# Down projection of the second MLP by pairs of output tiles, with seven block products for eight on 24 of 32 activation tiles

## What was changed

The first and the last group of four hidden tiles of the last down projection stay as they were. The 24 tiles between are taken in three groups of eight. In each group, 1024 hidden rows by 1024 tokens, four pairs of output tiles are made by seven block products each: M11, N1, N2, M21, N3, M22, N4, every one of 12 matmuls into one PSUM bank. The activation sides of these products are seven blocks per group: three are quarters of the hidden activations as they are, and four are sums, which VectorE makes during the up projection (`down_sums`) and which go to a new scratch. The blocks of a group are loaded and cut once and serve its four pairs. The weight sides are one whole tile (WA), one half tile (WD) and four sums (W1 to W4), which GpSimd makes. They are cut again for each of the twelve pairs. VectorE combines the seven products and adds them into X by eleven half-width operations a pair. The weights are laid out on the host for this order.

```diff
+GROUP_PAIRS = 4
+DPAIRS = 3 * GROUP_PAIRS
+M11, N1, N2, M21, N3, M22, N4 = range(PRODUCTS)
+W1, W2, WA, W3, W4, WD = range(BLOCKS)
...
+        B_AT = {M11: RB + 32 * KB, N1: RH + 16 * KB, N2: RH + 48 * KB, M21: RH, N3: RH + 32 * KB, M22: RB, N4: RB + 16 * KB}
+        B_HI = [at(f"B_HI{b}", [P, 4, HALF], F32R, B_AT[b]) for b in range(PRODUCTS)]
+        B_LO = [at(f"B_LO{b}", [P, 4, HALF], F32R, B_AT[b] + 8 * KB) for b in range(PRODUCTS)]
+        B_RAW = [at(f"B_RAW{b}", [P, 4, HALF], F32, B_AT[b] + 8 * KB) for b in range(PRODUCTS)]
+        D_SUM = [at(f"D_SUM{n}", [P, 4, P], F32, RB + 48 * KB + 2 * KB * n) for n in range(4)]
+        D_RAW = [RAW, at("D_RAW1", [P, 2, 1024], F32, RB + 56 * KB)]
+        D_KEPT, D_PART = [at(f"D_KEPT{n}", [P, HALF], F32, RC + 2 * KB * n) for n in range(2)]
...
+        D_PLACE = {WA: (0, 0), W1: (1, 0), W2: (1, 1), W3: (2, 0), W4: (2, 1), WD: (3, 0)}
+        D_READ = {W1: 2, W2: 3, WA: 4, W3: 5, W4: 6, WD: 7}
+        SUM_MADE = {W1: 1, W3: 2, W2: 3, W4: 4}
+        D_BANK = {M11: 4, N1: 5, N2: 6, M21: 7, N3: 0, M22: 1, N4: 6}
...
                 def store(p, order, f, c, half):
-                    tile = (p * 2 + 4 + f).v
+                    if m < 2 or p.c >= DPAIRS:
+                        to = HIDD[(p * 2 + 4 + f).v, :, half_of(half)]
+                    elif c == 1:
+                        return
+                    else:
+                        to = BD[(p + DPAIRS * {0: M11, 2: M21, 3: M22}[c]).v]
                     if order is not None:
                         sp.wait_ge(sem["h_made"], count_of(m, p, 4, order + 1).v)
-                    sp.dma_start(HIDD[tile, :, half_of(half)], HS[p % 2][:, c, :]
-                                 ).then_inc(sem[f"hs_out{p % 2}"], 16)
+                    sp.dma_start(to, HS[p % 2][:, c, :]).then_inc(sem[f"hs_out{p % 2}"], 16)
...
+            def down_pairs(store):
+                r, s, t0, u0 = MLPS[2]
+                p, h = Count(PAIRS - 1), 1
+                def load_block(b, g):
+                    a = DPAIRS * b + GROUP_PAIRS * g
+                    sp.dma_start(B_RAW[b][:], BD[a:a + GROUP_PAIRS].rearrange("j p s -> p j s")
+                                 ).then_inc(sem[f"b_in{b}"], 16)
+                def load_weights(q):
+                    a = t0 + T_D + 2 * q
+                    sp.dma_start(D_RAW[q % 2][:], wt[a:a + 2].rearrange("f p c -> p f c")
+                                 ).then_inc(sem[f"d_in{q % 2}"], 16)
+                sp.wait_ge(sem["product"], count_of(2, p, PRODUCTS, 1).v)
+                for b in range(2):
+                    sp.wait_ge(sem[f"pl_out{b}"], 64 * 3)
+                sp.dma_start(HRAWX[:], HIDD[0:4].rearrange("j p s -> p j s")).then_inc(sem["hr_in0"], 16)
+                store(p, 0, 0, 0, 0)
+                load_raw(sp, Count(t0 + UPS + 2))
+                sp.wait_ge(sem["hr_in0"], 64 * h + 16)
+                sp.dma_start(X[:, 0:4, :], XD[:, 0:4, :]).then_inc(sem["xm_lo"], 16)
+                load_raw(sp, Count(t0 + UPS + 3))
+                store(p, 2, 0, 1, 1)
+                sp.wait_ge(sem["hid_lo"], UPS * h + 4)
+                sp.dma_start(X[:, 4:8, :], XD[:, 4:8, :]).then_inc(sem["xm_hi"], 16)
+                store(p, 3, 1, 2, 0)
+                store(p, None, 1, 3, 1)
+                for b in range(2):
+                    sp.wait_ge(sem[f"hs_out{b}"], 64 * (PAIRS // 2) * 2 + 64 * 6)
+                sp.wait_ge(sem["td_out"], 16 * 3 * DPAIRS)
+                sp.wait_ge(sem["product"], count_of(2, p, PRODUCTS, 7).v)
+                load_block(M11, 0)
+                load_block(N1, 0)
+                sp.wait_ge(sem["w_lo"], tiles_cut(Count(t0 + UPS + 3)).v)
+                load_weights(0)
+                load_block(N2, 0)
+                sp.wait_ge(sem["hs_out0"], 64 * (PAIRS // 2) * 3)
+                load_block(M21, 0)
+                sp.wait_ge(sem["hs_out1"], 64 * (PAIRS // 2) * 3)
+                load_block(N3, 0)
+                load_weights(1)
+                sp.wait_ge(sem["acc_full"], u0 + 12)
+                load_block(M22, 0)
+                load_block(N4, 0)
+                for q in range(DPAIRS):
+                    g, j = divmod(q, GROUP_PAIRS)
+                    if q + 2 < DPAIRS:
+                        sp.wait_ge(sem["d_lo"], BLOCKS * (q + 1))
+                        load_weights(q + 2)
...
+                    if j == GROUP_PAIRS - 1 and q < DPAIRS - 1:
+                        for n, b in enumerate((M11, N1, N2, M21, N3, M22, N4)):
+                            sp.wait_ge(sem["d_prod"], PRODUCTS * q + n + 1)
+                            load_block(b, g + 1)
...
+                sp.wait_ge(sem["d_prod"], PRODUCTS * (DPAIRS - 1) + 2)
+                sp.dma_start(HRAW[1][:], HIDD[UPS - 4:UPS].rearrange("j p s -> p j s")).then_inc(sem["hr_in1"], 16)
+                load_raw(sp, Count(t0 + UPS + 6))
+                load_raw(sp, Count(t0 + UPS + 7))
...
+            for q in range(DPAIRS):
+                s1, s3, s2, s4 = (d[:] for d in D_SUM)
+                pool.wait_ge(sem[f"d_in{q % 2}"], 16 * (q // 2) + 16)
+                if q:
+                    pool.wait_ge(sem["d_lo"], BLOCKS * (q - 1) + W1 + 1)
+                pool.tensor_tensor(s1, d_raw(q, 1, 0), d_raw(q, 1, 1), ALU.add).then_inc(sem["d_sum"], 1)
+                if q:
+                    pool.wait_ge(sem["d_lo"], BLOCKS * (q - 1) + W3 + 1)
+                pool.tensor_tensor(s3, d_raw(q, 0, 0), d_raw(q, 1, 0), ALU.subtract).then_inc(sem["d_sum"], 1)
+                pool.wait_ge(sem["d_sum"], 4 * q + 1)
+                pool.tensor_tensor(s2, s1, d_raw(q, 0, 0), ALU.subtract).then_inc(sem["d_sum"], 1)
+                pool.wait_ge(sem["d_sum"], 4 * q + 3)
+                if q:
+                    pool.wait_ge(sem["d_lo"], BLOCKS * (q - 1) + W4 + 1)
+                pool.tensor_tensor(s4, d_raw(q, 0, 1), s2, ALU.subtract).then_inc(sem["d_sum"], 1)
...
+                    if m == 2 and not first:
+                        act.wait_ge(sem["td_made"], (p * 4 - 4).v)
...
+            def down_pairs(hid_hi):
+                r, s, t0, u0 = MLPS[2]
+                def b_hi(b, g):
+                    act.wait_ge(sem[f"b_in{b}"], 16 * g + 16)
+                    act.activation(B_HI[b][:], B_RAW[b][:], ACT.Copy).then_inc(sem["b_hi"], 1)
+                def d_hi(q, b):
+                    if q == 0:
+                        act.wait_ge(sem["acc_full"], u0 + 6 + 2 * D_PLACE[b][0])
+                    else:
+                        act.wait_ge(sem["d_prod"], PRODUCTS * (q - 1) + D_READ[b])
+                    if b in (WA, WD):
+                        act.wait_ge(sem[f"d_in{q % 2}"], 16 * (q // 2) + 16)
+                    else:
+                        act.wait_ge(sem["d_sum"], 4 * q + SUM_MADE[b])
+                    act.activation(d_place(W_HI, b), d_source(q, b), ACT.Copy).then_inc(sem["d_hi"], 1)
+                def keep_first(q):
+                    act.wait_ge(sem["d_prod"], PRODUCTS * q + 1)
+                    if q:
+                        act.wait_ge(sem["d_add"], 11 * (q - 1) + 9)
+                    else:
+                        act.wait_ge(sem["td_out"], 16 * 3 * DPAIRS)
+                        act.wait_ge(sem["hs_out1"], 64 * (PAIRS // 2) * 2 + 64 * 6)
+                    act.activation(D_KEPT[:], PS[:, D_BANK[M11], :], ACT.Copy).then_inc(sem["d_kept"], 1)
+                cut_hi(act, Count(t0 + UPS + AHEAD))
+                b_hi(M11, 0)
+                b_hi(N1, 0)
+                b_hi(N2, 0)
+                d_hi(0, W1)
+                d_hi(0, W2)
+                d_hi(0, WA)
+                b_hi(M21, 0)
+                b_hi(N3, 0)
+                d_hi(0, W3)
+                d_hi(0, W4)
...
+                    d_hi(q, WD)
+                    keep_first(q)
+                    if j == 0 and g:
+                        b_hi(M21, g)
+                    if last:
+                        break
+                    d_hi(q + 1, W1)
+                    if j == 0 and g:
+                        b_hi(N3, g)
+                    d_hi(q + 1, W2)
+                    if j == 0:
+                        b_hi(M22, g)
+                    d_hi(q + 1, WA)
+                    if refill:
+                        b_hi(M11, g + 1)
+                    if j == 0:
+                        b_hi(N4, g)
+                    d_hi(q + 1, W3)
+                    if refill:
+                        b_hi(N1, g + 1)
+                    d_hi(q + 1, W4)
+                    if refill:
+                        b_hi(N2, g + 1)
...
+                def down_sums(p, x):
+                    c11, c12, c21, c22 = (HS[x][:, c, :] for c in range(4))
+                    dve.wait_ge(sem["h_made"], count_of(m, p, 4, 4).v)
+                    if p.i is not None or p.c:
+                        dve.wait_ge(sem[f"hs_out{1 - x}"], ((p - 1) // 2 * 64 + 64 * (PAIRS // 2) * m + 64).v
```

(196 more changed lines are left out.)

35 lines of the change are left out of this document (32 added, 3 removed).

## The program it belongs to

```python
h = _modulate(_rmsnorm(x, norm_g[layer, 1]), sh2, sc2)
y = jnp.square(jax.nn.relu(h @ mlp_w_up[layer])) @ mlp_w_down[layer]
x = x + g2[:, None, :] * y
```

## Baseline

| | us |
|---|---|
| median of 3 runs | 2570.92 (2570.24 to 2571.94) |
| profiled execution, its own time | 2572.84 |
| span of its profile | 2571.1 |
| PE busy | 2513.3 (98%) |
| DVE busy | 1583.1 (62%) |
| ACT busy | 995.7 (39%) |
| POOL busy | 148.9 (6%) |

### One profiled run, no edit

How to read it: one execution, slowest core, us unless ns; L and a number is a source line. 1 busy time by engine, 2 the same in 40 slices (tenths; PEclk the granted TensorE clock), 3 DMA queues, 4 the chain that set the end, 5 groups by cost and what they waited for, 6 DMA issues and landing times.

```text
span 2571.1 us, 33672 instructions
## 1 busy us (share of the span) xinstructions
PE 2513.3 (98%) x12220; PEld 2053.6 (80%) x12220; DVE 1583.1 (62%) x1907; ACT 995.7 (39%) x1429; POOL 148.9 (6%) x155
## 2 busy tenths in 40 slices
PE   6999999999999999999999999999999999999999
PEld 4888888888888878888898887665788888888887
DVE  6878776668876666666633545777258655444442
ACT  5553343236444431111311335777236444311110
POOL 0000000000000000000000003665000000000000
PEclk9999999999999999999999999999999999999999
DMA  6335573213444475554142264654322322632311
GB/s 255 127 135 180 189 263 121 99 58 126 161 159 151 172 279 185 187 199 139 43 158 82 95 180 131 138 122 113 119 107 107 117 104 106 253 123 82 114 49 66
DMA packets 122981, 359.61 MB, mean 140 GB/s; under 512 B 12032, under 2 KB 28416, under 8 KB 118912
## 3 DMA queue, kind: packets, MB, share of 16 engines
q1 hardware_dynamic: 122880, 358.23, 41.4%
HBM read 270.10 MB, written 88.08 MB: 139 GB/s over the span
## 4 chain that ended last, share of the span: by engine, by line
PE 87%; DVE 6%; ACT 3%; DMA 2%; issue 1%; SPq 0%; ACTq 0%; DVEq 0%
PE PS L2091 25%; PE PS L2092 25%; PE PS L2093 25%; DVE KEEP L2012 2%; PE PS L2612 2%; PE PS L2597 2%; PE PS L2195 1%; PE PS L2197 1%; PE PS L2196 1%; PE PS L2577 1%; PE PS L2498 1%; ACT PS L1314 1%; PE PS L2578 1%; DVE T_RAW L1597 1%; DVE T_LO L1602 1%
## 5 line engine op out<-in xcount | busy, mean ns | idle before, releaser
L2091 PE MATMUL PS<-HID_HI,W_HI 128*128 128x512 f32 x1024 | 400.1, 391 | 5.4 <-DVE HID_LO L1648 5.0
L2093 PE MATMUL PS<-HID_HI,W_LO 128*128 128x512 f32 x1024 | 398.5, 389 | 0.0
L2092 PE MATMUL PS<-HID_LO,W_HI 128*128 128x512 f32 x1024 | 398.4, 389 | 0.0
L395 ACT ACTIVATE W_HI<-RAW 128x1024 fp32r<-128x1024 f32 x114 | 119.5, 1059 | 615.7 <-PE PS L2093 509.6
L1494 DVE SCALAR_TENSOR_TENSOR X<-PS,MODV,X 128x1024 f32<-128x1024 f32 x124 | 159.1, 1283 | 284.0 <-PE PS L2093 275.5
L2091 PE MATMUL PS<-H_HI,W_HI 128*128 128x512 f32 x700 | 277.6, 397 | 4.0 <-DVE H_LO L1438 2.8
L2093 PE MATMUL PS<-H_HI,W_LO 128*128 128x512 f32 x700 | 273.6, 391 | 0.0
L2092 PE MATMUL PS<-H_LO,W_HI 128*128 128x512 f32 x700 | 273.2, 390 | 0.0
L2091 PEld LDWEIGHTS PS<-HID_HI,W_HI 128*128 128x128 f32 x1024 | 192.2, 188 | 49.9 <-DVE HID_LO L1648 7.9
L2093 PEld LDWEIGHTS PS<-HID_HI,W_LO 128*128 128x128 f32 x1024 | 192.2, 188 | 40.0
L2092 PEld LDWEIGHTS PS<-HID_LO,W_HI 128*128 128x128 f32 x1024 | 192.2, 188 | 39.5 <-issue 0.2
(11 more groups left out here) (234 smaller groups left out, 4952.9 us busy)
## 6 DMA issues: line engine op xcount, KB each, us to landing
RAW<-in_wt SPq DMA_DIRECT2D x208, 512.0 KB, 4.0
MODRAW<-in_modw SPq DMA_DIRECT2D x96, 512.0 KB, 3.5
HRAW<-hid_scratch SPq DMA_DIRECT2D x14, 2048.0 KB, 9.1
hid_scratch<-TN SPq DMA_DIRECT2D x90, 256.0 KB, 2.2
hid_scratch<-SCR SPq DMA_DIRECT2D x84, 256.0 KB, 2.2
x_scratch<-X SPq DMA_DIRECT2D x3, 4096.0 KB, 13.8
X<-x_scratch SPq DMA_DIRECT2D x6, 2048.0 KB, 9.2
QK<-qk_scratch SPq DMA_DIRECT2D x16, 768.0 KB, 6.3
```

The costliest lines, as they stand in the source:

```text
L395: act.activation(ring_view(W_HI, n), raw_view(n), ACT.Copy).then_inc(sem["w_hi"], 1)
L2091: pe.matmul(dst, w_hi, m_hi, start=first, stop=False)
L2092: pe.matmul(dst, w_hi, m_lo, start=False, stop=False)
L2093: return pe.matmul(dst, w_lo, m_hi, start=False, stop=last)
```

## Expected

TensorE was taken to bound the kernel in the last down projection. 2571 us - 33 (matmuls) + 14 (group changes) + 4 (entry and exit) = 2556 us, range 2545 to 2568.

## On the chip

Change in run time: -0.28%.

| | before | after |
|---|---|---|
| median, us (12 runs each) | 2570.76 (2570.12 to 2573.35) | 2564.26 (2562.64 to 2566.54) |
| span of the profiled execution, us | 2571.1 | 2564.8 |
| PE busy, us | 2513.3 | 2488.6 |
| DVE busy, us | 1583.1 | 1704.8 |

The ratio is 0.9972, with a 95% interval of 0.9964 to 0.9981. The kernel is faster by 6.5 us where 15 were forecast.

The account below looks back on a forecast made before the run.

Parts of the forecast that it names:

- Saved matmuls: Last down projection, 24 of 32 activation tiles: 144 matmuls go at 0.228 us each, -32.8 us, all on the path.
- two group changes: New stage, passing to the next group: block cuts load VectorE and TensorE waits 7 us each time, +14 us.
- entry and exit: New stage's first blocks, then the last hidden group (9.1 us of load plus cuts): about 4 us of cost.
- The 7 us: TensorE waits put on each group change, where VectorE has 19 and 21 us of work in 19.1 us of TensorE.
- the half cuts at 0.68 us: VectorE in each pair: five half cuts at 0.68 us, part of 12.2 us of work per pair.
- the GpSimd sums at 1.04: GpSimd in each pair: four sums at about 1.04 us each, fitting into 19 us.
- 0.69 us for each combine: VectorE in each pair: eleven half-width combines at 0.69 us, part of 12.2 us of work per pair.
- 5 to 6 us for a block's load: New stage: each block first lands in 5 to 6 us, in time for its product 16 us later.
- busy without a gap: Last down projection before the change: TensorE has no gap at full clock, while VectorE works 21.3 us of 50.
- Up projection: 48 extra activation sums on VectorE, 0.68 us each, find enough idle time there.
- The strongest way to the other side: VectorE behind every pair, 3 us or more lost; twelve pairs plus group changes cost 50 us: 2588 us; slower given 0.07.
- GpSimd as helper: New stage: GpSimd's four sums per pair, about 1.04 us each, fit into 19 us; no cost term in the sum.

## Review

### Why the forecast had the direction right and the gain too large

**Saved matmuls: right.** The forecast was 144 matmuls of 0.228 us, 32.8 us, all on the path. The stage lost exactly 144 matmuls, and one starts every 0.227 us.

**The step that failed: the waits of TensorE that the new stage brings.** The forecast added 14 us for two group changes and 4 us for entry and exit. The trace has 18.3 and 9.3 us. Both mechanisms were the ones named, and both terms were too small, by 4.3 and 5.3 us.

**Main cause of the small gain: the block cuts on VectorE at the group changes.** The new stage goes through three groups of eight hidden tiles. When it passes to the next group, seven activation blocks are loaded and cut again while the pair products go on. VectorE is then busy for 33.3 of 33.4 us and TensorE for 26.5. With the blocks of the first group used throughout, and TensorE's matmuls all kept, both changes lost nothing, and the kernel took 2546.8 us in place of 2564.3. That is 17.5 us of the 26 given back. That run takes the loads and ScalarE's cuts away too. But five of the six gaps of a change end with a block's low cut on VectorE, which has no idle time there, and the loss goes with VectorE's work: its stretch from the first to the last block cut is 27.7 us, 25.5 without GpSimd's sums and 28.05 with the sums on VectorE, and the first change costs 8.4, 6.3 and 8.8 us. The forecast had named this mechanism. It had put 7 us on each change, and they cost 8.4 and 9.9. The 7 us were an allowance and not a sum: by the loads that the forecast gave (19 and 21 us of VectorE in two pairs of 19.1 us) VectorE falls only 2 us behind.

**What the 7 us left out.** First, VectorE and GpSimd slow each other. The forecast took the half cuts at 0.68 us and the GpSimd sums at 1.04 from stages where the two did not work side by side in this way. Here the groups of cuts took 0.87 to 1.46 us on average, those of sums 1.3 to 2.2. With the sums taken out, all half cuts were back at 0.68 us and the changes cost 6.3 and 7.7 us. That is 2.1 and 2.2 us less. The Trainium skill, "SBUF — State Buffer", section "Who interferes with whom", says that a VectorE instruction with two SBUF inputs contends with a GpSimd instruction that reads SBUF, and that one with at most one SBUF input does not, outside the modes in which VectorE uses both of its ports. The traces agree: the cuts have two SBUF inputs and slowed down, the adds with one operand in PSUM stayed at 0.69 us. Second, the clock: behind the last wait of the second change the matmuls start 0.43 us apart for 3.4 us at a granted clock of 0.50, which costs 1.6 us. Third, the forecast took 0.69 us for each combine, and the scaled adds into X, eight of a pair's eleven, take 0.75.

**Entry and exit: the terms and what they measured.** They cost 4.3 and 5.0 us. Of that, 3.3 us are half-rate stretches, for which the forecast had no term at all. The waits themselves are 2.6 and 3.3 us. In the first pair the wait is for the low cut of the last block, N4. The forecast had 5 to 6 us for a block's load, and the median was 7.7, but that is not what held it up. The last two blocks, M22 and N4, landed 5.7 and 8.0 us after issue, by about 2269 us, and then stood in the engines' queues:

```profile
2269.24 1.90 ACT L1321 ACTIVATE B_HI<-B_RAW 128x2048 fp32r<-128x2048 f32 x1
...
2272.39 1.90 ACT L1321 ACTIVATE B_HI<-B_RAW 128x2048 fp32r<-128x2048 f32 x1
```

```profile
2276.84 2.27 DVE L2064 TENSOR_TENSOR B_LO<-B_RAW,B_HI 128x2048 fp32r<-128x2048 f32 x1
```

ScalarE has no wait for either load. The low cut of N4 starts 2.6 us after its high cut has ended, behind adds and a weight cut on VectorE. No run here puts it ahead of them. At the exit, TensorE waits for an add that stands behind four cuts of 1.2 us on VectorE. With that add put ahead of the cuts the exit lost 1.3 us, and the kernel took 2561.6 us.

**A wait that the forecast did not see.** It read the old stage as busy without a gap. The trace of before has one wait in it, at 2262 us, which lost 1.9 us and is gone now. This went in the kernel's favour.

**The sum again, with measured terms:** -32.7 for the matmuls, +4.3 first pair, +18.3 changes, +5.0 exit, -1.9 for that wait. That is -7.0, against -6.3 in the spans and -6.5 in the medians. In this sum 4.9 us are the lower clock.

**Up projection: right.** The 48 extra sums on VectorE cost nothing that the traces show. From the sixteen small matmuls of the norm ahead of it, at 1912.3 us, to TensorE's first wait behind it, at 2216.0 us, the kernel before takes 303.8 us. In the kernel after the two stand at 1912.5 and 2216.3 us, also 303.8 us apart.

**The strongest way to the other side did not come.** It had VectorE behind in every pair, 3 us each. Outside the changes VectorE had time to spare and TensorE lost nothing, as from 2285 to 2340 us.

**GpSimd as helper: no gain.** The forecast let the sums fit beside the rest at no price. They save VectorE 4 x 0.68 = 2.7 us a pair and cost it 1.7. With the sums made by VectorE itself the kernel took 2563.1 us, against 2564.3; the gaps differed by 1.2 us, and a stage shifts by more than that between traces.

### What to carry to other kernels

Where an algorithm saves matmuls by adding work on another engine, compare the loads pair by pair, not over the stage: here VectorE had 30% to spare on average and none at the two places where a new block set was cut, and those two places took more than half of the gain, 18.3 of 32.7 us. For work that comes in such a burst, doubled buffers or cuts spread over the pairs before are worth a trial; neither was tried here, and whether the memory is there is open. The short operation for which TensorE waits goes ahead of the long ones in an engine's queue. At the exit this took 3.6 us of gaps away, with 2561.6 us measured against 2564.3.

### What the runs showed of the hardware that was not expected

- A wait of TensorE can have a second price. Behind single gaps that lost 2.2 to 3.8 us the matmuls started 0.43 us apart (1.2 GHz) for 3 to 5 us, which lost 1.5 to 2.6 us each time. It came in the first pair of all five traces of the new stage, and behind the single long wait at the exit in the four that had it. When the exit's wait was broken into gaps that lost 0.3 us it did not come. But at the first group change a gap that lost 2.6 us, after three to five shorter ones, brought none in three runs, while an equal gap at the second change did. So the length of the gap alone does not decide, and what does is left open.
- The lower clock cost nothing extra where TensorE did not set the pace. With the sums on VectorE a stretch that lost 2.5 us at half rate lay inside a group change, and the change cost 8.8 us against 8.4 without such a stretch. VectorE's stretch from the first to the last block cut had itself grown from 27.7 to 28.05 us.
- VectorE and GpSimd slow each other on fp32 operations with two SBUF operands: a half cut took 0.68 us and up to 1.78, and GpSimd's sum 1.3 us and up to 3.35.
